# Hi and lo halves of the PV product added on the vector engine, heads turned in pairs

## The edit

ScalarE copies only the low half (partitions 64 to 127) of the PV bank, to partitions 0 to 63 of `y_low`. VectorE adds it to the high half, which it reads from PSUM, in two instructions of 64 partitions by 256: even heads go to partitions 0 to 63 of `yT`, odd heads to 64 to 127. TensorE turns each pair of heads with one transpose. The PV bank comes free, and the turn may start, when VectorE has added. `fold` is gone.

```diff
-            def copy_yT(t, half):
+            def copy_low(t, half):
                 n = 2 * t + half
                 act.wait_ge(pv_done, 2 * (n + 1))
                 if n > 0:
-                    act.wait_ge(yT_done, n)
-                act.copy(yT[:, :, :], pv_bank(n).rearrange("p (h s) -> p h s", h=4)).then_inc(yT_copied, 1)
+                    act.wait_ge(yT_added, n)
+                act.copy(y_low[0:HALF, :, :],
+                         pv_bank(n)[HALF:P, :].rearrange("p (h s) -> p h s", h=4)).then_inc(y_low_copied, 1)
...
             def pv(j):
...
                 if j > 0 and j % 2 == 0:
-                    pe.wait_ge(yT_copied, j // 2)
+                    pe.wait_ge(yT_added, j // 2)
...
             def turn_y(t, half):
                 n = 2 * t + half
-                pe.wait_ge(yT_copied, n + 1)
+                pe.wait_ge(yT_added, n + 1)
                 bank = tp(("y", t, half))
-                if n == 0:
-                    pe.wait_ge(fold_ready, 1)
-                for h in range(4):
-                    mm = pe.matmul(bank[:, DH * h:DH * (h + 1)], yT[:, h, :], fold[:, :], start=True, stop=True)
+                for pair in range(2):
+                    mm = pe.transpose(bank[:, P * pair:P * (pair + 1)], yT[:, pair, :], ident[:, :])
                 mm.then_inc(yT_done, 1)
...
+            def add_yT(t, half):
+                n = 2 * t + half
+                dve.wait_ge(y_low_copied, n + 1)
+                if n > 0:
+                    dve.wait_ge(yT_done, n)
+                bank = pv_bank(n)[0:HALF, :].rearrange("p (h s) -> p h s", h=4)
+                for odd in range(2):
+                    last = dve.tensor_tensor(yT[HALF * odd:HALF * (odd + 1), :, :], bank[:, odd:4:2, :],
+                                             y_low[0:HALF, odd:4:2, :], ALU.add)
+                last.then_inc(yT_added, 1)
...
                     if m in last_units:
                         twice_silu(last_units[m])
+                    if h == 0 and t > 0:
+                        add_yT(t - 1, 1)
+                    if h == 4:
+                        add_yT(t, 0)
                     if h == YT_AT[0]:
                         y_rows(t, 0)
...
+            add_yT(T - 1, 1)
             y_rows(T - 1, 1)
```

More of the change, by code:

```diff
@@ L184, in hybrid_block @@
         ident = place("ident", [P, P], F32)
-        fold = place("fold", [P, DH], F32)
         nat = place("nat", [P, 2, BANK], F32)
@@ L193, in hybrid_block @@
         assert zone_k + 4 * B_W <= top[0]
-        yT = place("yT", [P, 4, P], F32, at=top[0])
+        yT = place("yT", [P, 2, P], F32)
+        y_low = place("y_low", [P, 4, P], F32, at=top[0])
         wT_sgu = place("wT_sgu", [P, G, P], F32)
@@ L326, in hybrid_block @@
         succ_ready = sem("succ_ready")
-        fold_ready = sem("fold_ready")
-        yT_copied = sem("yT_copied")
+        y_low_copied = sem("y_low_copied")
+        yT_added = sem("yT_added")
         yT_done = sem("yT_done")
@@ L578, in _ @@
                                pattern=[[-1, P]], channel_multiplier=1).then_inc(ident_ready, 1)
-            pool.wait_ge(ident_ready, 1)
-            pool.tensor_tensor(fold[:, :], ident[:, 0:DH], ident[:, DH:P], ALU.add).then_inc(fold_ready, 1)
             pool.memset(nhalf[:, :], -0.5).then_inc(setup_step, 1)
@@ L1015, in _ @@
                     if h == 0 and t > 0:
-                        copy_yT(t - 1, 1)
+                        copy_low(t - 1, 1)
                     if h == 4:
-                        copy_yT(t, 0)
+                        copy_low(t, 0)
                     hi_pT(t, h)
@@ L1025, in _ @@
                         y_square(t - 1)
-            copy_yT(T - 1, 1)
+            copy_low(T - 1, 1)
             y_square(T - 1)
```

## The program it belongs to

```python
p = jax.nn.softmax(scores, axis=-1).astype(v.dtype)
return jnp.einsum('bhqk,bqkd->bqhd', p, v_sel)        # 8 heads of 64, one V for all
...
ob = rmsnorm(yb.reshape(bsz, seq, B_HEADS, B_KV_DIM), gb).reshape(bsz, seq, B_WIDTH)
mixed = jnp.concatenate([oa * jax.nn.silu(a_z), ob * jax.nn.silu(b_z)], axis=-1)
x = x + jnp.einsum('bse,ed->bsd', mixed, w_out[l])
```

## Baseline

| what | value |
|---|---|
| median time | 600.96 us |
| span of the profiled execution | 597.3 us |
| busy over the span: PE, DVE, ACT, POOL | 94%, 75%, 63%, 38% |
| chain that ended last: PE, DVE, ACT | 52%, 25%, 4% |
| 385 to 415 us (30.00): PE, DVE, ACT busy | 29.27, 25.98, 17.03 us |
| 415 to 450 us (35.00): PE, DVE, ACT busy | 32.63, 28.01, 18.67 us |
| 450 to 490 us (40.00): PE, DVE, ACT busy | 36.68, 32.08, 22.05 us |
| 490 to 535 us (45.00): PE, DVE, ACT busy | 43.84, 32.34, 25.11 us |
| 535 to 576 us (41.00): PE, DVE, ACT busy | 38.00, 23.30, 20.56 us |
| granted TensorE clock, 385 to 597 us | 1.00 of full speed |

### One profiled run, no edit

One profiled execution on the slowest core, in us unless ns is written; L12 is line 12 of the kernel. 1 busy time (PEld: TensorE's weight loads), 2 busy tenths in 40 slices (PEclk: granted clock), 3 DMA queues, 4 the chain that ended last, 5 costly groups with the idle time before them and its releaser, 6 DMA issues.

```text
span 597.3 us, 9151 instructions
## 1 busy us (share of the span) xinstructions
PE 561.4 (94%) x3038; PEld 477.2 (80%) x3038; DVE 448.7 (75%) x1142; ACT 375.5 (63%) x743; POOL 229.4 (38%) x300
## 2 busy tenths in 40 slices
PE   8798999989999999979999997999989899999987
PEld 7796888868878888868878786888878788898866
DVE  4574788889999887778999557788777877657631
ACT  6573767757898885757877645655455455555510
POOL 5686432118865456675333425731011010102020
PEclk9899999989999999999999997899999999999999
DMA  8622210012321112212112337012201102020122
GB/s 238 223 72 62 63 36 18 2 36 73 105 88 38 53 37 54 71 36 54 35 54 88 98 120 224 0 54 72 81 26 49 58 10 62 19 72 2 36 71 70
DMA packets 39982, 39.69 MB, mean 66 GB/s; under 512 B 6144, under 2 KB 28160, under 8 KB 39936
## 3 DMA queue, kind: packets, MB, share of 16 engines
q1 hardware_dynamic: 38896, 39.11, 22.1%
q10 hardware_dynamic: 1040, 0.00, 0.1%
HBM read 30.72 MB, written 8.39 MB: 65 GB/s over the span
## 4 chain that ended last, share of the span: by engine, by line
PE 52%; DVE 25%; POOL 10%; issue 6%; ACT 4%; DMA 2%; DVEq 0%; SPq 0%; POOLq 0%; ACTq 0%
PE ps_proj L1071 15%; PE ps_proj L1237 11%; PE ps_proj L1207 5%; PE ps_lg L1099 4%; PE ps_lg L1098 4%; PE ps_tp L1192 4%; DVE y_a L1577 3%; DVE rank L1456 2%; POOL w_lo L620 2%; PE ps_lg L1237 2%; DVE eq L1456 2%; DVE cand L1467 2%; DVE delta L1472 2%; POOL stage L615 2%; POOL y_a L682 1%
## 5 line engine op out<-in xcount | busy, mean ns | idle before, releaser
L1071 PE MATMUL ps_proj<-w_hi,xT_hi 128*128 128x512 f32 (+1 forms) x432 | 166.4, 385 | 5.6 <-POOL w_lo L620 4.3
L1071 PE MATMUL ps_proj<-w_lo,xT_hi 128*128 128x512 f32 (+1 forms) x432 | 162.5, 376 | 0.0
L1071 PE MATMUL ps_proj<-w_hi,xT_lo 128*128 128x512 f32 (+1 forms) x432 | 162.4, 376 | 0.0
L908 ACT ACTIVATE ps_lg<-score,cand 128x768 f32<-128x768 f32 (+2 forms) x96 | 96.2, 1002 | 27.5 <-DVE cand L1467 27.5
L620 POOL TENSOR_TENSOR w_lo<-stage,w_hi 128x512 fp32r<-128x512 f32 x48 | 64.5, 1344 | 97.1 <-ACT w_hi L769 97.1
L1071 PEld LDWEIGHTS ps_proj<-w_hi,xT_hi 128*128 128x128 f32 x432 | 82.8, 192 | 19.9 <-POOL w_lo L620 5.6
L1071 PEld LDWEIGHTS ps_proj<-w_lo,xT_hi 128*128 128x128 f32 x432 | 82.5, 191 | 15.1
L1071 PEld LDWEIGHTS ps_proj<-w_hi,xT_lo 128*128 128x128 f32 x432 | 83.0, 192 | 12.4
L973 ACT CAST xT_hi<-ps_tp 128x512 fp32r<-128x512 f32 (+3 forms) x96 | 43.9, 483 | 63.8 <-PE ps_tp L1192 63.5
L1699 DVE TENSOR_TENSOR xT_lo<-ps_tp,xT_hi 128x512 fp32r<-128x512 f32 (+3 forms) x96 | 50.8, 553 | 33.7 <-ACT xT_hi L973 33.3
L732 POOL TENSOR_TENSOR yz<-hi_f,lo_f 128x512 f32<-128x512 f32 x8 | 10.3, 1285 | 124.7 <-DVE hi_f L1716 124.0
(11 more groups left out here) (176 smaller groups left out, 1169.2 us busy)
## 6 DMA issues: line engine op xcount, KB each, us to landing
stage<-in_w_in_dram SPq DMA_DIRECT2D x48, 256.0 KB, 2.6
x_in<-in_x_dram SPq DMA_DIRECT2D x8, 512.0 KB, 6.0
lo_f<-in_x_dram SPq DMA_DIRECT2D x7, 512.0 KB, 4.0
out_dram<-lo_f SPq DMA_DIRECT2D x7, 512.0 KB, 3.5
q_scratch<-nat SPq DMA_DIRECT2D x8, 256.0 KB, 2.1
q_in<-q_scratch SPq DMA_DIRECT2D x8, 256.0 KB, 3.3
stage<-in_w_out_dram SPq DMA_DIRECT2D x8, 256.0 KB, 2.7
z_scratch<-nat SPq DMA_DIRECT2D x8, 256.0 KB, 2.0
```

The lines of the kernel that those rows point to most:

```text
L908: act.activation(ps_lg[i % 2][:, 0:keys(t)], score[:, sc_off[t]:sc_off[t] + keys(t)], ACT.Sign, bias=cand[:, t:t + 1].bitcast(F32), scale= ...
L1071: mm = pe.matmul(ps_proj[u % 2][:, 0:n], a[:, k, rows], b[:, k, 0:n], start=(k == 0 and i == 0), stop=(k == KB - 1 and i == 2))
```

## A guess before measuring

TensorE was taken to set most of the attention's pace, with short hand-overs to ScalarE and VectorE. Terms: -5 (turns at h = 1), -1.3 (early tiles), +1.7 (adds), about -4.6 us, to 596.4 us; range 591.5 to 601.5 us.

## Measured

The edit cost 0.85% of the run time.

After the change the kernel takes 605.90 us (median of 9 runs, 602.81 to 607.12), beside 600.51 us of the kernel before in the same series: a ratio of 1.0085, with a 95% interval of 1.0065 to 1.0105. It became slower by 5.4 us. The two profiled executions lie further apart, 597.3 and 604.8 us; each is one execution, so the medians decide.

A forecast was written before the change was run, and what follows sets the result against it.

The forecast's parts named there:

- the sum of what the adds cost: At h = 5 of four to six tiles, the adds put the split about 0.3 us late: 1.2 to 1.8 us.
- The gain: Time saved by shorter turns: 5 us at h = 1 plus 1.3 us for early tiles.
- The price of a turn: On TensorE, two transposes of about 0.22 us replace eight passes of 0.85 us, saving 0.63 us per turn.
- Its places: Eight turns at h = 1 count fully, half of four in early tiles; at h = 5 of late tiles, nothing.
- the 10 us of work that were to leave TensorE: In the attention, 0.63 us saved on TensorE in each of 16 turns: 10 us of work.
- The adds were sized well in themselves: VectorE's two adds of 64x256 take about 0.8 us per turn, 13 us in all.
- the delay of the split in the late tiles: At h = 5, adds start after ScalarE's copy and end some 0.3 us behind the split's old start.
- VectorE's idle time of 2.50 us: VectorE sat idle 2.50 us before the split of the probabilities; the adds fall into that time.
- The way to the other side: VectorE paces tiles where busy over 80%; each add delays row maximum and split 0.5 us or more; 606 us, slower 0.16.

The follow-up runs named there:

- the short turn alone: The changed kernel without VectorE's adds: ScalarE copies the whole bank, TensorE turns two of its four pieces, half the heads left out; 597.61 us, ratio 0.9948.
- one add: The changed kernel with only the even heads' add; the odd heads are left out, their half of `yT` set to zero; 600.13 us, ratio 0.9988.

## Review

### Why the prediction was wrong

The main cause: VectorE's two adds, 0.85 us per turn of y, stand in its program order ahead of the split of the probabilities, the row maximum and the scaling of y, and the scaling frees the bank that TensorE needs for its next transposes. Put into the old kernel alone, with the old turn kept, they made it 606.0 us against 600.7: 5.3 us, where the whole change measured 5.4. (The eight heads of a tile are turned in two lots: the first at h = 5, the second at h = 1 of the next tile.)

- The step that failed is the sum of what the adds cost: "At h = 5 of four to six tiles this lies on the path: 1.2 to 1.8 us". It was 5.3 us. The delay was counted at a third of the places and put at nothing at h = 1, where the turn was taken as the path and VectorE as free. In the trace with the adds alone the seven turns at h = 1 of tiles 1 to 7 made the kernel 4.3 us longer, about 1.5 us of it in one stretch at half the clock; the six at h = 5 of tiles 2 to 7 made it 2.8 us longer.
- Nor was VectorE free at h = 1. In the old kernel's last tile the scaling waited just 0.38 us for the turn there; without that wait, as with the short turn and no add, it came 3.73 us after the copy in place of 4.01. The adds' delay of 0.39 us ate that, and it came after 4.12 us. At h = 5 of tiles 2 and 3 the delay is 0.81 and 0.59 us, for there the row maximum comes right behind the adds.
- The gain was over-sized as well: 6.3 us were forecast, and with the short turn alone and no add the kernel took 597.6 us, 3.1 us less than before. The price of a turn was right, 0.63 us forecast: from its first pass to TensorE's next instruction it takes 0.84 us before, and 0.22 after where TensorE does not wait in between. Its places were wrong. In the trace with the short turn alone the eight turns at h = 1 gave about 1.6 us and not 5, 0.6 of it by the last one, in the tail; in tiles 3 to 5 they gave nothing, since VectorE, not the turn, set the scaling there already.
- Of the 10 us of work that were to leave TensorE its busy time shows 5.5. Part of the difference is that the profiled execution after has 20.5 us at half the clock in the attention, where the one before has 10.2, and a pass of 0.39 us takes 0.63 there.
- The adds were sized well in themselves, 0.8 us forecast and 0.85 measured, and so was the delay of the split in the late tiles, 0.3 us forecast and 0.39 measured: the forecast let the adds fall into VectorE's idle time of 2.50 us, but noted that they can start only when ScalarE's copy has ended. It did not carry this to the other places. The Trainium skill, page "VectorE: DVE Perf Modes", section "The TRN2 errata — SBUF-src ops pay a fixed extra latency per instruction", gives a formula for fp32 adds of two tensors, from which 424 ns for 256 elements is an estimate; the trace is near it, with 417 ns at 64 partitions and one of the two inputs in PSUM.
- Gain and loss did not add up as terms of one sum either. Measured alone they are -3.1 and +5.3 us, which would be +2.2; together they were +5.4. They lie on two paths that meet at the scaling, and the later one counts. With the adds in place the turn is worth nothing clear of the noise: with each turn blown up to eight passes again the changed kernel took 604.8 us, beside its 605.9.
- The way to the other side that the forecast named, VectorE in program order as the real pace and 606 us, is what happened in the main. It had been given 16%. Its condition, VectorE busy over 80%, was not needed: from 490 us on VectorE was busy for 72% and then 57% of the time before the change, and the adds still cost about 0.4 us a turn at h = 5 there.

What stays open is the clock's share. In the profiled executions of all four kernels with an add the granted clock fell to 0.50 for 3.4 us between 440 and 448 us, behind a wait of TensorE for the scaling; before, and with the short turn alone, it did not. That wait was 2.67 us after the change, 2.34 with one add, 2.02 with eight passes and 2.00 with the adds alone; it was 1.69 us before and 2.29 with the short turn alone. So the length of this wait does not by itself decide. The old kernel's stretches (us, busy time of each engine, granted clock behind POOL):

```profile
438.00:440.00 2.00, 0.59 (x3) 0.55 (x4) 1.86 (x5) 0.57 (x3) 0.56 (x1) 1.00 0.00 0
440.00:442.00 2.00, 1.68 (x11) 1.40 (x11) 2.00 (x5) 1.44 (x4) 0.73 (x1) 1.00 0.00 0
```

The changed kernel's, at the same place of the work:

```profile
439.00:441.00 2.00, 0.20 (x2) 0.00 (x0) 2.00 (x3) 0.59 (x1) 0.00 (x0) 1.00 0.00 0
441.00:443.00 2.00, 0.96 (x5) 0.74 (x5) 1.86 (x6) 0.77 (x2) 1.10 (x1) 0.95 0.00 0
443.00:445.00 2.00, 1.85 (x7) 1.68 (x8) 2.00 (x5) 0.98 (x3) 0.18 (x1) 0.50 0.06 19
```

TensorE, busy 0.59 of 2 us before, is busy 0.20 of 2 us after, and then the clock goes from 2.4 to 1.2 GHz. From the exponential of head 2 to that of head 3 of tile 4 it takes 5.21 us before, 5.22 with the short turn alone, 6.66 after and 6.78 with the adds alone: about 1.5 us in these executions. That the adds bring this fall is likely, not shown: one profile of each kernel has it or lacks it. The Trainium skill, page "TensorE: Matmul & The Clock Gate", section "HAM oscillation — how this bites in real kernels", tells of a kernel whose clock fell behind each of TensorE's waits for data; these traces agree only in part, for the wait of 2.29 us had no fall behind it. Two more half-speed stretches after the change, near 477 and 494 us, are in no other of the six profiles, the two with the same short turn included; what brings them is open. Over all executions the mean granted clock is 0.981 before, 0.980 after and 0.981 with the adds alone, which speaks against a large share of the clock in the 5.4 us; that share is not measured.

### What to carry to other kernels

Idle time in front of an instruction is room for new work only from the moment at which the new work's own inputs are ready; here, of 2.50 us of idle time, only about 0.5 us lay behind the copy on which the adds depend, so two adds of 0.85 us delayed the split by 0.39 us, and the second of them took the kernel from 600.1 to 605.9 us. Such a delay has to be counted at every place where the engine sets the pace, not only where it was first seen. When work moves from one engine to another, follow both paths to the point where they meet and take the later one, instead of adding the gain on one to the loss on the other. An engine that is busy 94% of the span may still be led by one at 75% wherever the second frees its buffers.

### What the runs showed of the hardware

ScalarE's copy of 64 partitions by 512 takes as long as that of 128 by 512, 582 and 586 ns; and behind the one that moves partitions 64 to 127 to 0 to 63, ScalarE's next instruction started 0.61 us after the copy's start, in all 15 places of the changed kernel that can be compared, against 0.48 us behind the whole copy before. Half the data cost the next instruction 0.12 us more. With the short turn and no add, where the copy is whole again, it is 0.48 us once more. Why is not shown.
